# The ends of a dense stage and the start of the next, worked token tile by token tile

**Profile.** How to read it: one execution, slowest core, us unless ns; L and a number is a source line. 1 busy time by engine, 2 the same in 40 slices (tenths; PEclk the granted TensorE clock), 3 DMA queues, 4 the chain that set the end, 5 groups by cost and what they waited for, 6 DMA issues and landing times.

```text
span 2962.9 us, 34242 instructions
## 1 busy us (share of the span) xinstructions
PE 2832.2 (96%) x13288; PEld 2344.1 (79%) x13288; DVE 2052.1 (69%) x2900; ACT 1691.6 (57%) x2275; POOL 33.0 (1%) x55
## 2 busy tenths in 40 slices
PE   7999999999989999999999899899899899898998
PEld 6888888788877888888888688777688788777786
DVE  5677655657777889988998755496755554686553
ACT  5556544555557777777777654446444443554543
POOL 0000000000000000000000000000000000000000
PEclk9999999999999999999999999999999999999999
DMA  6434555544448999999999955444455555443552
GB/s 231 155 130 143 171 185 185 171 156 141 135 170 311 345 350 353 357 343 352 353 354 346 325 169 184 164 165 151 140 186 185 173 184 193 152 156 130 176 184 102
DMA packets 173657, 633.63 MB, mean 214 GB/s; under 512 B 19520, under 2 KB 19520, under 8 KB 173488
## 3 DMA queue, kind: packets, MB, share of 16 engines
q1 hardware_dynamic: 170752, 621.88, 60.8%
q0 software_dynamic: 2736, 9.49, 0.9%
HBM read 629.20 MB, written 2.10 MB: 213 GB/s over the span
## 4 chain that ended last, share of the span: by engine, by line
PE 88%; DVE 8%; ACT 2%; issue 1%; DMA 1%; SPq 0%; DVEq 0%; ACTq 0%; POOLq 0%
PE ps L1399 26%; PE ps L1401 26%; PE ps L1400 26%; DVE wlo L780 2%; PE ps L1530 2%; DVE CA L1273 2%; PE ps L1610 1%; PE ps L1657 1%; PE ps L1431 1%; PE ps L1516 1%; PE ps L1517 1%; DVE Z L1360 0%; DMA raw<-in_W 0%; ACT whi L317 0%; DVE X L1210 0%
## 5 line engine op out<-in xcount | busy, mean ns | idle before, releaser
L780 DVE TENSOR_TENSOR wlo<-raw,whi 128x1024 fp32r<-128x1024 f32 x1182 | 1386.6, 1222 | 487.9 <-ACT whi L317 481.5
L317 ACT ACTIVATE whi<-raw 128x1024 fp32r<-128x1024 f32 x1182 | 1186.7, 1057 | 492.3 <-PE ps L1401 489.4
L1399 PE MATMUL ps<-whi,XH 128*128 128x512 f32 (+1 forms) x2064 | 818.6, 397 | 28.6 <-DVE XL L799 16.2
L1401 PE MATMUL ps<-whi,XL 128*128 128x512 f32 (+1 forms) x2064 | 805.0, 390 | 0.0
L1400 PE MATMUL ps<-wlo,XH 128*128 128x512 f32 (+1 forms) x2064 | 804.9, 390 | 0.0
L1399 PEld LDWEIGHTS ps<-whi,XH 128*128 128x128 f32 x2064 | 391.2, 190 | 114.5 <-DVE XL L799 19.1
L1401 PEld LDWEIGHTS ps<-whi,XL 128*128 128x128 f32 x2064 | 390.9, 189 | 82.2
L1400 PEld LDWEIGHTS ps<-wlo,XH 128*128 128x128 f32 x2064 | 391.6, 190 | 76.6 <-issue 0.5
L1399 PE MATMUL ps<-whi,XEH 128*128 128x512 f32 x704 | 281.5, 400 | 1.4 <-DVE XEL L1061 1.4
L1401 PE MATMUL ps<-whi,XEL 128*128 128x512 f32 x704 | 275.9, 392 | 0.0
L1400 PE MATMUL ps<-wlo,XEH 128*128 128x512 f32 x704 | 274.7, 390 | 0.0
(11 more groups left out here) (366 smaller groups left out, 2635.7 us busy)
## 6 DMA issues: line engine op xcount, KB each, us to landing
raw<-in_W SPq DMA_DIRECT2D x1182, 512.0 KB, 4.9
GP<-in_ffn_post_g POOLq DMA_DIRECT2D x4, 512.0 KB, 3.9
X<-in_x SPq DMA_DIRECT2D x1, 1024.0 KB, 5.1
skew<-RB POOLq DMA_DIRECT2D x4, 256.0 KB, 2.8
RB<-skew POOLq DMA_DIRECT2D x8, 128.0 KB, 6.0
GP<-in_mix_post_g POOLq DMA_DIRECT2D x2, 512.0 KB, 4.2
out<-X SPq DMA_DIRECT2D x1, 1024.0 KB, 4.0
mload<-in_cum_sums POOLq DMA_DIRECT2D x1, 768.0 KB, 8.7
```

The lines of the kernel that those rows point to most:

```text
L317: act.activation(k.whi[:, slot, part], k.raw[:, at, part], ACT.Copy).then_inc(*k.up("act_hi"))
L780: dve.tensor_tensor(k.wlo[:, at, part], k.raw[:, at, part], k.whi[:, slot, part], ALU.subtract).then_inc(*k.up("dve_lo"))
L1399: pe.matmul(ps, xh, k.whi[:, slot, cols], start=first, stop=False)
L1401: mm = pe.matmul(ps, xl, k.whi[:, slot, cols], start=False, stop=last)
```

**Old kernel.**

| what | value |
|---|---|
| median of 3 runs | 2966.77 us |
| profiled execution, its own time | 2964.75 us |
| its span | 2962.9 us |
| PE busy | 2832.2 us (96%) |
| DVE busy | 2052.1 us (69%) |
| ACT busy | 1691.6 us (57%) |
| mean granted TensorE clock | 0.980 |
| chain that ended last | PE 88%, DVE 8%, ACT 2%, issue 1%, DMA 1% |
| GB<-in_final_norm in that chain | 5.24 us, from 1693.22 us |

**Task.**

```python
def first_block(x, ...):
    for layer in range(DEPTH):
        x = x + hybrid_mixer(rms_norm(x, norm_mix[layer]), ...)
        h = rms_norm(x, norm_ffn[layer])
        x = x + (swiglu(h, ...) if layer % 2 == 0 else moe_swiglu(h, ...))
    return rms_norm(x, final_norm)

def second_block(x, ...):
    for l in range(DEPTH):
        h = swiglu_ffn(rmsnorm(x, ffn1_pre_g[l]), ffn1_w_gu[l], ffn1_w_down[l])
        x = x + 0.5 * rmsnorm(h, ffn1_post_g[l])
        h = mixing_sublayer(rmsnorm(x, mix_pre_g[l]), ...)
        x = x + rmsnorm(h, mix_post_g[l])
        h = swiglu_ffn(rmsnorm(x, ffn2_pre_g[l]), ffn2_w_gu[l], ffn2_w_down[l])
        x = x + 0.5 * rmsnorm(h, ffn2_post_g[l])
    return x
```

**Patch.** The last two slabs of a dense stage, and the first two of the next, are no longer run slab by slab with both tiles in each. They are run as a pair: both slabs' products of tile 0, then both slabs' products of tile 1. At a mark inside a pair (`ENTRY` and the 14 in `leave`, in units of a pair's sixteenths) TensorE transposes one tile of X. The result is added, and X split, one tile after the other, ScalarE and VectorE taking one weight slab between the two tiles (`owed`, `early`). ScalarE issues a square root of one column before it needs the table (`root_table`). x is loaded in four parts, the output stored in two, the gain of the final norm is requested before the experts and not after them, and the indexer's products move from PSUM banks 4 and 5 to bank 2.

```diff
@@ -251,6 +253,9 @@
     return f"m{l}.{'fvq'[s]}{g}"
+ENTRY = {"m0.n": ("x", 2, 6, 4), "f0n": ("m0.out", 4, 6, 4), "m1.n": ("f0.out", 2, 6, 4), "e.n": ("m1.out", 4, 6, 0), "g10n": ("fin.out", 2, 6, 8),
+         "x0m.n": ("g10p.out", 2, 6, 8), "g20n": ("x0m.p.out", 2, 4, 8), "g11n": ("g20p.out", 2, 6, 8),
+         "x1m.n": ("g11p.out", 2, 6, 8), "g21n": ("x1m.p.out", 2, 4, 8)}
 ORDER2 = [3, 0, 1, 2] + list(range(4, 12))
@@ -329,14 +338,42 @@
             act.activation(k.XH[:, j, :], bank[:, 0:S], ACT.Copy, scale=gain(2 * b))
             act.activation(k.XH[:, j + 1, :], bank[:, S:], ACT.Copy, scale=gain(2 * b + 1)).then_inc(*k.up("act_split", f"{tag}{b}.h"))
+    def split_tile(self, tag, t, gain):
+        act, k = self.eng, self.k
+        bank = ENTRY[tag][1 + t]
+        for h in range(2):
+            act.wait_ge(*k.at(f"{tag}.tp{t}{h}"))
+            for c in range(4):
+                x = act.activation(k.XH[:, 4 * h + c, t * P:(t + 1) * P], k.ps[:, bank + h, c * P:(c + 1) * P], ACT.Copy, scale=gain(4 * h + c))
+            x.then_inc(*k.up("act_split", f"{tag}.h{t}{h}"))
+    def root_table(self):
+        k = self.k
+        self.eng.activation(k.rooted, k.eps, ACT.Sqrt)
     def norm_in(self, tag, gain):
         act, k = self.eng, self.k
-        self.turned(tag, gain)
+        if tag in ("m0.n", "f0n", "m1.n", "e.n"):
+            self.root_table()
+        self.split_tile(tag, 0, gain)
+        if self.finish:
+            self.finish(1)
+            self.finish = None
+        self.hi()
+        self.early = 1
+        self.split_tile(tag, 1, gain)
         for t in range(NT):
             act.activation(k.XN[:, t, :], k.X[:, t, :], ACT.Square, accum_out=k.ss[:, t:t + 1]).then_inc(*k.up("act_step"))
         act.wait_ge(*k.now("act_step"))
         act.activation(k.rsin, k.ss, ACT.Sqrt, scale=1.0 / D, bias=k.eps).then_inc(*k.up("act_step", f"{tag}.rms"))
+    def hi_pair(self):
+        self.hi(2 - self.early)
+        self.early = 0
     def first_group(self, l, n):
@@ -530,6 +567,8 @@
     def down(self, T, tiles, between=None):
         for j in range(FT // 2):
+            if j == FT // 2 - 1 and self.finish:
+                self.finish(0)
             self.hi()
             if j == 0:
...
+            act.activation(k.rs[:, t:t + 1], k.ss[:, t:t + 1], ACT.Sqrt, scale=1.0 / D, bias=k.eps).then_inc(*k.up("act_step", f"fin.rms{t}"))
+    def post(self, T, t, ready, src, junk):
+        act, k = self.eng, self.k
+        if t == 0:
+            self.root_table()
+        act.wait_ge(*k.at(f"{ready}{t}"))
+        act.activation(junk, src(t), ACT.Square, accum_out=k.ss[:, t:t + 1]).then_inc(*k.up("act_step", f"{T}.ss{t}"))
...
-    def post(self, T, ready, src):
-        act, k = self.eng, self.k
-        junk = flat(k.XH[:, 0:4, :])
-        act.wait_ge(*k.at(ready))
-        for t in range(NT):
-            if t:
-                act.wait_ge(*k.at(T + ".g1"))
-            act.activation(junk, src(t), ACT.Square, accum_out=k.ss[:, t:t + 1]).then_inc(*k.up("act_step", f"{T}.ss{t}"))
-            act.wait_ge(*k.now("act_step"))
-        act.activation(k.rs, k.ss, ACT.Sqrt, scale=1.0 / D, bias=k.eps).then_inc(*k.up("act_step", T + ".rms"))
+        act.activation(k.rs[:, t:t + 1], k.ss[:, t:t + 1], ACT.Sqrt, scale=1.0 / D, bias=k.eps).then_inc(*k.up("act_step", f"{T}.rms{t}"))
     def ff2(self, T, col):
@@ -799,12 +842,44 @@
             dve.scalar_tensor_tensor(out=k.XL[:, j + 1, :], in0=bank[:, S:], scalar=gain(2 * b + 1), in1=k.XH[:, j + 1, :], op0=ALU.mult,
                                      op1=ALU.subtract).then_inc(*k.up("dve_split", f"{tag}{b}.l"))
+    def rest_tile(self, tag, t, gain):
+        dve, k = self.eng, self.k
+        bank = ENTRY[tag][1 + t]
+        for h in range(2):
+            dve.wait_ge(*k.at(f"{tag}.h{t}{h}"))
+            for c in range(4):
+                j = 4 * h + c
+                x = dve.scalar_tensor_tensor(out=k.XL[:, j, t * P:(t + 1) * P], in0=k.ps[:, bank + h, c * P:(c + 1) * P], scalar=gain(j),
+                                             in1=k.XH[:, j, t * P:(t + 1) * P], op0=ALU.mult, op1=ALU.subtract)
+            x.then_inc(*k.up("dve_split", f"{tag}.l{t}{h}"))
+    def rest_tiles(self, tag, gain):
+        if self.finish:
+            self.finish(0)
+        self.rest_tile(tag, 0, gain)
+        self.lo(self.owed)
+        self.owed = 0
+        if self.finish:
+            self.finish(1)
+            self.finish = None
+        self.rest_tile(tag, 1, gain)
     def norm_in(self, tag, gain):
         dve, k = self.eng, self.k
-        self.turned(tag, gain)
+        self.rest_tiles(tag, gain)
         dve.wait_ge(*k.at(f"{tag}.rms"))
         dve.reciprocal(k.rsin, k.rsin).then_inc(*k.up("dve_step", f"{tag}.rs"))
+    def add(self, T, t, ready, src):
+        dve, k = self.eng, self.k
+        dve.wait_ge(*k.at(f"{ready}{t}"))
+        for h in range(2):
@@ -990,12 +1065,9 @@
                 self.turned(T + "ya", None, KT // 2, 0, 4, (k.CVH, k.CVL))
                 self.lo()
         self.turned(T + "yb", None, KT // 2, KT // 2, 6, (k.CVH, k.CVL))
-        self.lo(2)
-        for j in range(2):
-            self.lo()
-            dve.wait_ge(*k.at(f"{T}w2.mm{j}"))
-            xs = k.X[:, :, j * CW:(j + 1) * CW]
-            dve.tensor_tensor(xs, ps[:, 2 * j:2 * j + 2, :], xs, ALU.add).then_inc(*k.up("dve_x", T + "out"))
+        self.lo(3)
+        self.owed = 1
+        self.finish = lambda t: self.add(T + "out", t, T + "w2.mm", lambda t: ps[:, t:t + 3:2, :])
     def gate(self, T, g, tiles, norm):
@@ -1030,7 +1102,10 @@
     def down(self, T, tiles, between=None):
         for j in range(FT // 2):
-            self.lo()
+            if tiles == NT and j == FT // 2 - 1:
+                self.owed = 1
+            else:
...
+            self.step(dve.reciprocal(k.rs[:, t:t + 1], k.rs[:, t:t + 1]))
+            if t == 0:
+                dve.wait_ge(*k.at("fin.g"))
+            for h in range(2):
+                part = slice(h * CW, (h + 1) * CW)
+                dve.scalar_tensor_tensor(out=k.X[:, t, part], in0=k.X[:, t, part], scalar=k.rs[:, t:t + 1], in1=k.GB[:, part], op0=ALU.mult,
+                                         op1=ALU.mult).then_inc(*k.up("dve_x", f"fin.out{t}{h}"))
+    def post(self, T, t, src, scale):
+        dve, k = self.eng, self.k
+        rs = k.rs[:, t:t + 1]
+        if t == 0:
+            dve.wait_ge(*k.at(T + "g"))
+        dve.wait_ge(*k.at(f"{T}.ss{t}"))
+        dve.tensor_tensor(k.XN[:, t, :], src(t), k.GP[:], ALU.mult).then_inc(*k.up("dve_step"))
+        dve.wait_ge(*k.at(f"{T}.rms{t}"))
+        self.step(dve.reciprocal(rs, rs))
         if scale != 1.0:
-            self.step(dve.tensor_scalar(k.rs, k.rs, scale, None, ALU.mult))
+            self.step(dve.tensor_scalar(rs, rs, scale, None, ALU.mult))
         for h in range(2):
-            for t in range(NT):
-                x = k.X[:, t, h * CW:(h + 1) * CW]
-                dve.scalar_tensor_tensor(out=x, in0=k.XN[:, t, h * CW:(h + 1) * CW], scalar=k.rs[:, t:t + 1], in1=x, op0=ALU.mult, op1=ALU.add).then_inc(*k.up("dve_x", f"{T}.out{h}"))
+            x = k.X[:, t, h * CW:(h + 1) * CW]
+            dve.scalar_tensor_tensor(out=x, in0=k.XN[:, t, h * CW:(h + 1) * CW], scalar=rs, in1=x, op0=ALU.mult, op1=ALU.add).then_inc(*k.up("dve_x", f"{T}.out{t}{h}"))
...
+        for term in terms:
+            mm = self.term(slot, at, *term)
         mm.then_inc(*k.up("pe_slab", event))
         self.n += 1
+    def term(self, slot, at, ps, xh, xl, cols, first, last):
+        pe, k = self.eng, self.k
+        pe.matmul(ps, xh, k.whi[:, slot, cols], start=first, stop=False)
+        pe.matmul(ps, xh, k.wlo[:, at, cols], start=False, stop=False)
+        return pe.matmul(ps, xl, k.whi[:, slot, cols], start=False, stop=last)
+    def pair(self, first, second, events, split=None, between=None):
+        pe, k = self.eng, self.k
+        slots, ats = [self.slot()], [self.place_of()]
+        self.n += 1
+        slots.append(self.slot())
+        ats.append(self.place_of())
+        self.n += 1
+        for t in range(NT):
+            for s, terms in enumerate((first, second)):
+                half = len(terms) // 2
+                if between:
+                    between(8 * t + 4 * s)
+                if t == 0:
+                    pe.wait_ge(k.of("dve_lo"), 2 * (self.n - 2 + s) + 2)
+                if split:
+                    pe.wait_ge(*k.at(f"{split}.l{t}{1 if half == KT else s}"))
+                for i, term in enumerate(terms[t * half:(t + 1) * half]):
+                    if between and i:
+                        between(8 * t + 4 * s + 4 * i / half)
+                    mm = self.term(slots[s], ats[s], *term)
+                if t == 0 and s == 1 and events[0]:
+                    mm.then_inc(*k.up("pe_prod", events[0]))
+                elif t == 1:
+                    mm.then_inc(*k.up("pe_slab", events[1 + s]))
```

(144 more changed lines are left out.)

41 lines of the change are left out of this document (14 added, 27 removed).

**Forecast.** TensorE, busy 96% of the span, was taken to bound the kernel. Savings of 25, 5, 8, 2 and 1 us, less 3 us given back, made 38 us off 2966.8: 2929 us predicted, range 2914 to 2946.

**Outcome.** The kernel needs nearly the same time, 0.22% less.

The changed kernel takes 2959.64 us (median of 18 runs, 2954.06 to 2965.17) against 2965.28 us (18 runs) before: a ratio of 0.9978, 95% interval 0.9972 to 0.9985. That is 5.6 us faster, where the prediction had 38 us off its 2966.8. The profiled execution took 2955.16 us, with a span of 2953.4 us; single runs now spread over 11 us, where they spread over 5.

A forecast was written before the change was run, and what follows sets the result against it.

The forecast's parts named there:

- The direction: Whole kernel: faster by over 0.2% at chance 0.95, within 0.2% at 0.03, slower by over 0.2% at 0.02.
- the first block's places: First block: two mixer ends and the dense end save 5 us, the start of the kernel 1 us.
- the final norm's 8 us: Final norm: of its 12.1 us wait for X the gain's load, now issued before the experts, is part; saves 8 us.
- two mixer ends and a dense end: First block, ends of two mixers and of the dense stage: about 2 us saved each, 5 us together.
- the start: Start of the kernel: the change saves 1 us.
- The five places after a normed sublayer: Where a normed sublayer ends: each tile's chain runs under the other's products, saving some 5 us each, 25 us.
- about 3 us of waits: Each of the five places after a normed sublayer: about 3 us of waiting kept after the change.
- 16.2 us of waiting for XL: Waiting counted with the five places' 31.2 us for X: 16.2 us for XL over eight times.
- The last norm and store: End of the kernel: doing the store and the last norm by tiles gives 2 us.
- The second block's two mixers: Second mixer, where VectorE is the limit, and more, smaller instructions: 3 us given back.

**Why the prediction was wrong.**

The forecast was 2929 us and the kernel takes 2959.6 us, 30.6 us more and outside the range. The direction was right. What came out, 5.6 us of gain and not 38, is a gain of the second block and the store that the first block's places mostly take back. One term of the forecast had the wrong sign, the first block's, and another, the final norm's 8 us, was worth nothing that shows in the time. Below, the lag is how much later a matmul starts than the one of the same number in the kernel before, in the profiled executions.

**The main cause.** The first block's places were put down as worth 6 us (5 for two mixer ends and a dense end, 1 for the start). This is the step that failed. They lose instead: with that block alone put back, the kernel took 2949.97 us, 9.7 us less than changed. The forecast gave each place a gain without asking how much waiting it had that could be hidden. There the result is added to X with no norm between, and the old code already ran half of a mixer's add under the last slab, so that before the change TensorE waited only 1.3 us for X at a mixer's end and 2.4 us at the dense end (before the change, us in total, times, longest):

```profile
PE ps L1431 <- DVE X L998: 2.6, 2, 1.3
PE ps L1431 <- DVE X L1046: 2.4, 1, 2.4
```

Against that little the change set three costs of order on engines that take their work in turn:

- The mixers' lower bounds come to VectorE behind tile 1's split, and TensorE stood 1.9 and 2.1 us for them; after the first of these waits their eight products took 5.4 us, not 3.6. With the lower bounds computed earlier the lag ahead of the router was 3.6 us, not 8.8, and the time 3.7 us less in medians, with runs that overlap.
- Ahead of the router VectorE put a weight slab of 2.4 us between tile 0's split and tile 1's add, and too few products were left to hide the add under. With the slab moved behind, and the table load gone there, TensorE's wait for X fell from 6.1 to 2.3 us and the time by 2.9 us.
- The early square root was to hide a table load, but at these places ScalarE reaches it only when X has been transposed, so that its 1.28 us delay XH. At the router the load starts at 880.62 us, 0.02 us after the slab before it ends, and the next activation at 881.91, 1.29 us later. The Trainium skill ("ScalarE: Activation LUTs", What ACT_TABLE_LOAD costs) gives 1283 ns for the load and a drain of 1380 ns beside it for every switch. The trace agrees with the load and shows no such drain.

With these mended (no early square root in the whole first block) and the tile order kept, the kernel took 2947.99 us, 11.7 us less than changed, and it reached the experts level with the kernel before (0.2 us behind, where the changed kernel was 14.1).

The start, put down as a gain of 1 us, is the largest single loss of the lag, 5.6 us, and 2.6 us of it stayed when the lower bounds were mended. TensorE's wait for XL there grew from 8.8 to 13.9 us. Before and then after the change, when SyncE asks for x and for the first weights:

```profile
0.81 0.45 SPq L286 DMA_DIRECT2D X<-in_x  x1
1.31 10.52 SPq L281 DMA_DIRECT2D raw<-in_W  x12
```

```profile
0.81 1.81 SPq L294 DMA_DIRECT2D X<-in_x  x4
2.67 9.54 SPq L286 DMA_DIRECT2D raw<-in_W  x12
```

The four requests for x put the first weight request off by 1.36 us, and ScalarE, which must round weights ahead of the split of X, began that rounding 1.26 us later; its early table load then added 1.28 us. No run puts the single request for x back alone; with the three repairs 1.2 us of lag were left at the start.

**The final norm** was put down as worth 8 us, from its wait of 12.1 us for X, of which the load of the gain was thought to be a part. The wait did fall to 7.0 us, and yet with that place put back the kernel took 2956.1 us, 3.5 us less, at the edge of what the runs can tell apart; that kernel waited 9.8 us for X, not 12.1. The load was a small part: requested late again, with the tile order kept, the wait was 7.6 us. Three things took the gain. First, requesting the gain vector early set it and the three loads queued behind it among the weight loads of the first expert, where the DMA share is 0.99: 2.2 us of slip, gone when the request was moved back. Second, the products no longer follow 16 transposes in a row, but wait 3.6 us for XL in two stops. Third, they start at half clock. First products after the norm, before the change and then after it:

```profile
1707.31 0.50 PE L1399 MATMUL ps<-whi,XH 128*128 128x512 f32 x1
1708.11 0.40 PE L1399 MATMUL ps<-whi,XH 128*128 128x512 f32 x1
1708.80 0.39 PE L1399 MATMUL ps<-whi,XH 128*128 128x512 f32 x1
```

```profile
1717.72 0.77 PE L1485 MATMUL ps<-whi,XH 128*128 128x512 f32 x1 [1.63 <-DVE XL L853]
1719.14 0.63 PE L1485 MATMUL ps<-whi,XH 128*128 128x512 f32 x1
1720.42 0.51 PE L1485 MATMUL ps<-whi,XH 128*128 128x512 f32 x1
```

From one of these lines to the next is three products: 0.7 to 0.8 us before, 1.3 to 1.4 us after. The granted clock was 0.98 from 1707 to 1712 us before and 0.63 from 1717 to 1722 us after. In the kernel before, the half clock (0.50 from 1691 to 1707 us) fell on the wait and the transposes; now it falls on products. Over the eight profiled executions this holds with some spread: none and 3 products at half speed after the 16 transposes in the two kernels with the old order there, 6 to 13 in the six with the new.

**What held.** The five places after a normed sublayer were put down at 25 us and gave 23.3 (4.9, 4.4, 6.2, 3.4 and 4.3), by the mechanism forecast: tile 0's chain disappears under tile 1's products, and about 3 us of waits were left, as reckoned (0.76, 0.20 and 1.96 us at the place around 2140 us). The size is partly luck: in the profiled executions of six other kernels with the same second block they gave 18.6 to 23.3 us. Of the 16.2 us of waiting for XL that the forecast counted beside these places' waits for X, 8.8 were one wait at the start of the kernel and 2.6 lay in the first block; only 4.8 were at the five places. The last norm and store gave 4.6 us where 2 were forecast. The second block's two mixers gave back 3.5 us where 3 were forecast, all of it in the second one; in the six other executions they gave back 3.3 to 6.4, up to 5.2 of it in the first. No run isolates why.

**The account.** The gain fell short by 32.4 us, 5.6 and not 38 (the time missed by 30.6, since the kernel before was itself 1.5 us faster in this comparison than the 2966.8 us that the forecast started from). First block 6 + 9.7 and final norm 8 + 3.5 make 27.2 of the 32.4. The two parts weren't put back together in one kernel, so they may overlap. The other 5.2 us aren't assigned; that five of the seven executions with this second block gained only 14.4 to 16.5 us in it (five places less two mixers), where 22 were forecast, is where to look.

**What to carry to other kernels.**

Before a boundary is overlapped, ask of each of its instances how much waiting it has and what products are left to hide it: a place with 1.3 us of wait has nothing to give, while reordering still charges it. On engines that work in order, list what stands between the pieces that were split (a weight slab, a table load, another stage's small work), since each becomes a wait of the next tile. And read a shortened wait together with the waits behind it: at the final norm 5.1 us less for X brought nothing that shows in the time.

**What the runs showed of the hardware.**

TensorE's clock makes equal code unequal. The way from the dense stage to the second mixer (the same matmuls, from the one at 500 us on) is the same code in the kernel before and in the changed kernel with its first block put back, and took 67.6 and 69.8 us. A part of it in both (PE, PEld, DVE, ACT and POOL busy, clock, DMA share, GB/s), before and then in the other:

```profile
538.00:553.00 15.00, 11.24 (x57) 9.07 (x56) 8.16 (x25) 10.59 (x19) 0.00 (x0) 1.00 0.31 94
```

```profile
538.00:553.00 15.00, 11.86 (x47) 9.33 (x46) 8.28 (x26) 10.26 (x19) 0.00 (x0) 0.77 0.23 75
```

The wait for X was 2.4 us in both, but the granted clock was 1.00 in one and 0.77 in the other, with products at the lower level (1.2 GHz) right after the wait: 10 matmuls fewer in the same 15 us. The two pitches were 0.43 and 0.23 us a product. The Trainium skill ("TensorE: Matmul & The Clock Gate", What's actually happening) says that the gate knows two rates, half and full, set by how busy the engine has been. The pitches agree. So one place can gain or lose some 2 us by the clock with no change of code, as much as the smaller effects above. The clock also goes with the wider spread after the change: the six shortest of the 18 runs (2954.1 to 2957.5 us) had a mean granted clock of 0.986 or 0.987, the other twelve 0.983 to 0.985. No run isolates what makes it so.
